# The fp32r products of a two-block transformer kernel read and written from the last column to the first

## The chip, the cores and the metric

The kernel runs on one core of one Trainium2 chip. The metric is the device time of one launch in microseconds: 969.95 us, the median of 3 runs (969.51 to 970.71).

## The reference

Two blocks run one after the other on one sequence of 256 tokens of width 1024, all in fp32.

```python
x = x + gated_branch_mixer(rmsnorm(x), ...)          # w_in 1024 x 6144, conv, pool, short conv, w_o
x = x + memory_cross_attention(rmsnorm(x), rmsnorm(mem), ...)
x = x + hierarchical_moe(rmsnorm(x), ...)            # 16 experts of 256, top 2 within one of 4 groups
x = rmsnorm(x)
# second block
mixed = concat(axial_gqa_attention(...), hgrn2_group(...)) @ w_out   # after h @ w_in
x = x + rmsnorm_2(mixed)
x = x + rmsnorm_2(memory_cross_attention_2(...))
x = x + rmsnorm_2(conv_ffn(...))                     # d_ff 2816, a conv of 3 taps along the tokens
```

## The kernel before

The activations lie turned, as [128 partitions, 8 tiles, 256 tokens], so that one product has 128 weights columns as its stationary operand and 256 tokens as its moving columns. The weights come from HBM as a stream of chunks; each chunk is two halves of 128 x 1024 floats (512 KB), and SyncE loads the halves in the order of use into six buffers `raw`.

Most halves are split: ScalarE rounds a half to fp32r (`wh`, line 1689), VectorE subtracts it from the raw half and keeps the rest (`wl`, line 2191). Four slots hold such pairs. An activation is split in the same way (`xh`, `xl`, or `yh`, `yl`). `three` (line 739) then issues three fp32r products for one fp32 product: high by high, high by low, low by high. It calls `matmul` (line 723), a helper through which TensorE issues all products but its transposes. Some halves are "native": they are used from `raw` as plain fp32, without a split. A product whose operands are plain fp32 shows in the trace as two matmuls and two weight loads; an fp32r product shows as one of each. The trace prints both as f32.

Which operand moves, and how many columns it has:

- `project`, `columns`, `project_two`, `two_units`, `project_mix_two`, and `columns` within `steps` (line 1329): weights stationary, 256 tokens moving (`xh`, `xl`, `yh`, `yl`).
- `project_rows` (line 761): activations stationary, 256 weight columns moving.
- the branch products of the mixer (`cy_h`, `ay_h` and their low parts): 256 tokens moving.
- the experts, `up_and_gate` (line 1249) and `expert_down` (line 1278): 512 weight columns moving. `down` of the last feed-forward (line 1342) likewise.
- `gather_other` (line 1213): 384 columns of a one-hot matrix moving, and 128 in the gather before it; `turn_x` (line 1175): 128 columns of an identity; `scatter` (line 1297): 256 columns of `back`.

A PSUM bank holds 512 floats per partition, so one product fills a bank or a contiguous half or quarter of it. All outputs of this kernel run forwards with step one. Units of one bank each go round over banks 0 to 3; VectorE or ScalarE takes a unit when the semaphore `half_done` of its last product has come, and the product that uses the bank again waits for `unit_free` or `act_free` in `free_bank`.

One group of plain fp32 products reads its moving columns in an order other than one run: `level` (line 1422), the gated scan of the second block. Its moving operand comes from `by_side` (line 420), with `G` = 1024:

```python
def by_side(x, start, n, h):
    return view(x[:, start:start + 1], (2 * h, n // (2 * h)), (G + h, 2), (1, h))
```

At level i the helper's h is 2 to the power i - 1. So level 1 reads single floats, jumping by 1025 forwards and 1023 back in turn; level 2 reads two neighbouring floats between jumps, level 3 four, and so on. Level 8 reads 128 columns in one run. Each level has two heads pairs, of 4 products each, 16 matmuls in the trace. All of them write contiguous quarters of a bank.

The order of the work is written out by hand. Each engine has its own program, and they meet at semaphores alone.

Of the kernel before, what the change touches and what calls it, by code (L numbers as in the profile page):

```python
# [31 lines left out]
F32R = mybir.dt.float32r  # L32
# [173 lines left out]
def build(nc, stream, xt_in, memt_in, mem2t_in, small_in, const_in, mask_in, router_in, moe_in, gain_in, out_rows):  # L206
    ctx = ExitStack()
    with ctx:
# [511 lines left out]
        def _(pe):  # L720
            units = UnitCount()

            def matmul(out, w, x, start, stop, **kw):
                return nc.tensor.matmul(out, w, x, start=start, stop=stop, **kw)  # L724

            def wait_raw(c):
# [12 lines left out]
            def three(out, a_h, a_l, b_h, b_l, start, stop, **kw):  # L739

                matmul(out, a_h, b_h, start, False, **kw)
                matmul(out, a_h, b_l, False, False, **kw)
                return matmul(out, a_l, b_h, False, stop, **kw)
# [2533 lines left out]
```

## Time and profile before

| | before |
|---|---|
| median of 3 runs | 969.95 us |
| span of the profiled execution | 967.3 us |
| time around the span (median less span) | 2.65 us |
| TensorE busy | 953.8 us, 99% |
| weight loads busy | 879.5 us, 91% |
| VectorE busy | 758.7 us, 78% |
| ScalarE busy | 526.8 us, 54% |
| DMA, mean over the span | 184 GB/s |
| mean granted TensorE clock | 0.998 |

The span runs from the first to the last instruction of one profiled execution; no time of the whole launch is given for that execution alone, so the median of the runs stands for it. A matmul's duration in the trace covers its way through the array, and the next one starts before it has ended. What a matmul costs in a dense stream is the distance from its start to the start of the next, not its duration.

### The profile page before, as it was taken

The page shows a single profiled execution, that of the slowest core. Times are in us where ns is not written, and L with a number is a line of the kernel's source. Part 1 is how long each engine was busy: PE and PEld are TensorE (multiplying, and loading weights), DVE is VectorE, ACT ScalarE, POOL GpSimd, SP SyncE. Part 2 cuts the span into 40 slices and gives each one's busy share as a digit, 9 for nine tenths or more (in the row PEclk, how much of TensorE's full clock was granted, in tenths as well). Part 3 has the DMA queues.
Part 4 walks back from the last instruction along what each step waited for, and adds up shares of the span by engine and source line. Part 5 has one row for each costly group of instructions (what it writes and reads, how often), then busy time and mean ns, then how long its engine had stood idle before and what let it go on. Part 6 is the DMA issues. An engine that isn't in the chain of part 4 may idle for free.

```text
span 967.3 us, 16826 instructions
## 1 busy us (share of the span) xinstructions
PE 953.8 (99%) x6616; PEld 879.5 (91%) x6618; DVE 758.7 (78%) x1145; ACT 526.8 (54%) x762; POOL 41.2 (4%) x42
## 2 busy tenths in 40 slices
PE   9999999999999999999999999999999999999997
PEld 6999999999999988888889999987999898999996
DVE  5699999899757887788869788866484479787876
ACT  4445545734443766677754546553564565555554
POOL 0002002000102000000001000000100120000000
PEclk9999999999999999999999999999999999999999
DMA  8945655365530787977963534123362256555541
GB/s 298 344 162 178 214 173 201 105 219 197 174 122 1 258 279 271 322 280 284 321 249 131 175 127 165 37 88 118 122 217 89 87 197 218 179 198 187 184 163 43
DMA packets 49602, 178.34 MB, mean 184 GB/s; under 512 B 5632, under 2 KB 5888, under 8 KB 49280
## 3 DMA queue, kind: packets, MB, share of 16 engines
q1 hardware_dynamic: 47952, 172.51, 51.7%
q10 hardware_dynamic: 1584, 4.92, 1.4%
q8 instruction: 45, 0.74, 0.3%
q14 instruction: 21, 0.17, 0.1%
HBM read 176.36 MB, written 1.05 MB: 183 GB/s over the span
## 4 chain that ended last, share of the span: by engine, by line
PE 90%; DVE 7%; DMA 1%; ACT 1%; issue 1%; DVEq 0%; SPq 0%; ACTq 0%
PE psum L724 89%; DVE wl L2191 2%; DVE work L2191 1%; DVE memn L2191 1%; PE psum L966 1%; DMA xT<-x_t_in 1%; DMA raw<-stream_in 1%; PE psum L1274 0%; DVE work L3040 0%; ACT wh L1689 0%; DVE xl L2229 0%; DVE rstd L2219 0%; DVE ypair L2315 0%; DVE xh L2224 0%; DVE work L3103 0%
## 5 line engine op out<-in xcount | busy, mean ns | idle before, releaser
L1689 ACT CAST wh<-raw 128x1024 fp32r<-128x1024 f32 x302 | 313.8, 1050 | 281.7 <-PE psum L724 262.8
L2191 DVE TENSOR_TENSOR wl<-raw,wh 128x1024 fp32r<-128x1024 f32 x302 | 362.4, 1234 | 64.6 <-ACT wh L1689 61.7
L724 PE MATMUL psum<-xh,wh 128*128 128x256 f32 x1024 | 289.0, 282 | 1.9 <-DVE wl L2191 1.6
L724 PE MATMUL psum<-xl,wh 128*128 128x256 f32 x1024 | 285.7, 279 | 0.0
L724 PE MATMUL psum<-xh,wl 128*128 128x256 f32 x1024 | 285.6, 279 | 0.0
L724 PEld LDWEIGHTS psum<-xh,wh 128*128 128x128 f32 x1024 | 192.5, 188 | 5.0 <-DVE wl L2191 2.1
L724 PEld LDWEIGHTS psum<-xl,wh 128*128 128x128 f32 x1024 | 192.5, 188 | 0.6
L724 PEld LDWEIGHTS psum<-xh,wl 128*128 128x128 f32 x1024 | 192.5, 188 | 0.0
L724 PE MATMUL psum<-wh,slots 128*128 128x512 f32 x320 | 101.6, 391 | 0.0
L724 PE MATMUL psum<-yh,wh 128*128 128x256 f32 x256 | 72.0, 281 | 0.5 <-DVE wl L2191 0.5
L724 PE MATMUL psum<-yl,wh 128*128 128x256 f32 x256 | 71.5, 279 | 0.0
L724 PE MATMUL psum<-yh,wl 128*128 128x256 f32 x256 | 71.4, 279 | 0.0
L724 PEld LDWEIGHTS psum<-wh,slots 128*128 128x128 f32 x320 | 60.1, 188 | 12.4
L724 PE MATMUL psum<-wl,slots 128*128 128x512 f32 x160 | 62.3, 389 | 0.0
L2191 DVE TENSOR_TENSOR work<-psum,rstd 128x512 f32<-128x512 f32 x38 | 26.0, 690 | 40.0 <-PE psum L724 39.8
L2315 DVE SCALAR_TENSOR_TENSOR ypair<-work,small,ypair 128x256 f32<-128x256 f32 x120 | 52.0, 502 | 0.0
L2146 POOL TENSOR_TENSOR sq<-sq 128x512 f32<-128x512 f32 x18 | 26.9, 1494 | 536.5 <-ACT sq L1616 536.2
L724 PEld LDWEIGHTS psum<-yh,wh 128*128 128x128 f32 x256 | 48.1, 188 | 1.6 <-issue 1.2
L724 PEld LDWEIGHTS psum<-yl,wh 128*128 128x128 f32 x256 | 48.1, 188 | 0.0
L724 PEld LDWEIGHTS psum<-yh,wl 128*128 128x128 f32 x256 | 48.1, 188 | 0.0
L724 PE MATMUL psum<-memn,raw 128*128 128x256 f32 x160 | 37.6, 383 | 0.0
L3040 DVE SCALAR_TENSOR_TENSOR work<-work,small 128x256 f32<-128x256 f32 x88 | 36.7, 480 | 0.7 <-ACT work L1616 0.7
(289 smaller groups left out, 1508.9 us busy)
## 6 DMA issues: line engine op xcount, KB each, us to landing
raw<-stream_in SPq DMA_DIRECT2D x325, 512.0 KB, 4.6
memn<-mem_t_in ACTq DMA_DIRECT2D x2, 1024.0 KB, 11.0
out_rows<-work SPq DMA_DIRECT2D x4, 256.0 KB, 2.2
const<-const_in ACTq DMA_DIRECT2D x1, 581.0 KB, 5.2
xT<-x_t_in SPq DMA_DIRECT2D x2, 256.0 KB, 4.7
xT<-x_t_in ACTq DMA_DIRECT2D x2, 256.0 KB, 5.5
raw<-stream_in SPq DMA_DIRECT2D x2, 256.0 KB, 5.4
mask<-mask_in ACTq DMA_DIRECT2D x1, 512.0 KB, 15.6
```

The costliest lines, as they stand in the source:

```text
L724: return nc.tensor.matmul(out, w, x, start=start, stop=stop, **kw)
L966: last = nc.tensor.transpose(psum[:, u % UNITS, m * T + t * P:m * T + (t + 1) * P], probs[:, (base + h) % 4, t, m * P:(m + 1) * P], ident)
L1689: nc.scalar.copy(wh[:, SLOT[c], :], raw[:, c % RAW, :]).then_inc(hi_ready, 1)
L2146: nc.gpsimd.tensor_tensor(sq[:, 0:2, :], sq[:, 0:2, :], sq[:, 2 * m:2 * m + 2, :], ALU.add).then_inc(sq_added, 1)
L2191: return v.tensor_tensor(out, a, b, op)
L2315: ins = v.scalar_tensor_tensor(aacc[:, c, :], x, sm("conv_w", 4 * j + c), aacc[:, c, :], ALU.mult, ALU.add)
L3040: v.scalar_tensor_tensor(fconv[:, f % 2, j, :], upad2[:, f % 2, j, tap:tap + T], w, fconv[:, f % 2, j, :], ALU.mult, ALU.add).then_inc(fco ...
```

## The change

`matmul` turns the access patterns of its output and of its moving operand round when the moving operand is fp32r: each innermost dimension starts at its last element and steps by minus one. The stationary operand is as before. Column j of the moving operand is still written to column j of the bank, so what is summed where stays the same. Plain fp32 and bf16 products, transposes, all other engines, all semaphores and the number of instructions are as before.

```diff
+            def backwards(ap):
+
+                step, n = ap.ap[-1]
+                return bass.AP(ap.tensor, ap.offset + (n - 1) * step, [*ap.ap[:-1], [-step, n]])
+
             def matmul(out, w, x, start, stop, **kw):
+                if x.dtype == F32R:
+                    out, x = backwards(out), backwards(x)
                 return nc.tensor.matmul(out, w, x, start=start, stop=stop, **kw)
```

## Rows read from the trace of the kernel before

**Rows 1.** The page: busy us of each engine, and the granted clock in 40 slices

```profile
PE 953.8 (99%) x6616; PEld 879.5 (91%) x6618; DVE 758.7 (78%) x1145; ACT 526.8 (54%) x762; POOL 41.2 (4%) x42
PEclk9999999999999999999999999999999999999999
```

**Rows 2.** The page: the chain that ended last, by engine and by line

```profile
PE 90%; DVE 7%; DMA 1%; ACT 1%; issue 1%; DVEq 0%; SPq 0%; ACTq 0%
```

**Rows 3.** Timeline (start, us, engine, line, what), TensorE, fp32r of 256 columns

```profile
99.76 0.28 PE L724 MATMUL psum<-xl,wh 128*128 128x256 f32 x1
...
100.93 0.28 PE L724 MATMUL psum<-xh,wl 128*128 128x256 f32 x1
```

**Rows 4.** Timeline, TensorE, fp32r of 512 columns in an expert

```profile
419.98 0.39 PE L724 MATMUL psum<-wl,hid_h 128*128 128x512 f32 x1
...
421.56 0.39 PE L724 MATMUL psum<-wh,hid_l 128*128 128x512 f32 x1
```

**Rows 5.** Timeline, TensorE, fp32r of 128 columns in the turn

```profile
312.77 0.27 PE L724 MATMUL psum<-ident_r,xh 128*128 128x128 f32 x1
...
313.32 0.27 PE L724 MATMUL psum<-ident_r,xl 128*128 128x128 f32 x1
```

**Rows 6.** Groups of matmuls by form (busy us, mean ns; idle before), TensorE

```profile
L724 PE MATMUL psum<-xh,wh 128*128 128x256 f32 x1024 | 289.0, 282 | 1.9 <-DVE wl L2191 1.6 <-DVE xl L2229 0.2
L724 PE MATMUL psum<-yh,wh 128*128 128x256 f32 x256 | 72.0, 281 | 0.5 <-DVE wl L2191 0.5
L724 PE MATMUL psum<-wh,xh 128*128 128x256 f32 x96 | 27.5, 286 | 0.3 <-DVE wl L2191 0.3
L724 PE MATMUL psum<-cy_h,wh 128*128 128x256 f32 x32 | 9.3, 290 | 0.0
L724 PE MATMUL psum<-back,slots 128*128 128x256 f32 x64 | 7.6, 279 | 0.0
L724 PE MATMUL psum<-xh,router_h 128*20 128x256 f32 x8 | 2.4, 302 | 0.0
```

**Rows 7.** The same view: fp32r of 512, 384 and 128 columns

```profile
L724 PE MATMUL psum<-wh,slots 128*128 128x512 f32 x320 | 101.6, 391 | 0.0
L724 PE MATMUL psum<-wl,slots 128*128 128x512 f32 x160 | 62.3, 389 | 0.0
L724 PE MATMUL psum<-wh,hid_h 128*128 128x512 f32 x80 | 32.6, 408 | 0.0
L724 PE MATMUL psum<-wh,act_h 128*128 128x512 f32 x88 | 22.7, 394 | 0.0
L724 PE MATMUL psum<-slot_of,turn_h 128*128 128x384 f32 x16 | 4.4, 353 | 0.0
L724 PE MATMUL psum<-slot_of,turn_h 128*128 128x128 f32 x16 | 2.7, 292 | 0.0
L724 PE MATMUL psum<-ident_r,xh 128*128 128x128 f32 x16 | 4.2, 303 | 0.0
```

**Rows 8.** Timeline, TensorE, plain fp32: levels 1, 2, 3 and 8

```profile
598.76 2.79 PE L724 MATMUL psum<-ypair,sq 128*128 128x128 f32 x16
...
607.04 2.09 PE L724 MATMUL psum<-ypair,sq 128*128 128x128 f32 x16
...
614.57 1.95 PE L724 MATMUL psum<-ypair,sq 128*128 128x128 f32 x16
...
647.85 1.95 PE L724 MATMUL psum<-ypair,work 128*128 128x128 f32 x16
```

**Rows 9.** Timeline, TensorE, plain fp32 of 256 columns in one run

```profile
654.70 3.62 PE L724 MATMUL psum<-ypair,work 128*128 128x256 f32 x16
```

**Rows 10.** One tile's instructions (duration ns min/median/max, first and last start): `ypair`

```profile
L724 PE MATMUL psum<-ypair,sq x112: 272/275/334, 598.8 to 643.8; 128*128 128x128 f32 x112
L724 PE MATMUL psum<-ypair,work x32: 273/327/379, 647.9 to 657.9; 128*128 128x128 f32 x16, 128*128 128x256 f32 x16
```

## The prediction

> **What bounds the kernel now.** I read the page's busy line first. The reader is to see in it that TensorE works 953.8 us of a 967.3 us span, which leaves 13.5 us idle, and that its clock stands at the top digit in all forty slices [rows 1], so the full level of 2.4 GHz. The chain of waits says the same from the other end: 90% of what ended last is TensorE's own work, 7% VectorE's [rows 2]. Busy time can't say what one product costs, so I went on to the timeline for distances between starts. Ten fp32r products of 256 columns lie 1.17 us apart from first to last, 117 ns each [rows 3]. Seven steps of 512 columns take 1.58 us, 226 ns each [rows 4]. Five of 128 columns take 0.55 us, 110 ns each [rows 5].
>
> From 256 to 512 columns a product grows by 109 ns, which is 0.426 ns a column: one column per tick of the full clock, with about 8 ns over. At 128 columns this pace would give 54 + 8 = 62 ns, but the step is 110. The other thing that each product needs there is a weight load of its own, so I take 110 ns as the price of a load, and the column stream as the bound from 256 columns up. The two are close: at 256 columns the stream wins by 7 ns.
>
> **How much work the change touches.** The groups by form give the counts. Of 256 columns: 3 x 1024 with `xh`, `xl` moving, 3 x 256 with `yh`, `yl`, 3 x 96 and 3 x 32 with weights moving (the 32 are `yh`, `yl` in rows), 6 x 32 of the mixer's branches, 64 of the scatter, 3 x 8 of the router; the first of each pattern stands there [rows 6]. They add up to 3072 + 768 + 288 + 96 + 192 + 64 + 24 = 4504. Of 512 columns: 320 + 160 + 3 x 80 + 3 x 88 = 984. Of 384 columns 2 x 16, and of 128 columns 2 x 16 for the gather and 2 x 16 for the turn [rows 7]. In all 5584 of 6616 matmuls. Their share of the time is 4504 x 117 = 527 us, 984 x 226 = 222 us, and about 5 + 7 us for the rest: 761 us, most of the span. No engine hides any of it, so every nanosecond added to each product counts 5584 times, 5.6 us. Against it stand at most the 13.5 us of idle time, in which a slower TensorE would no longer wait.
>
> **Part by part.** *Instructions, loads, waits, DMAs.* The change adds and moves none: the same 5584 products with the same weights, the same semaphores on the same last products. Cost 0.
>
> *When results come.* A bank's reader waits for the end of the last product, whatever the order within it, and no reader looks at a part of a product. Cost 0.
>
> *Reading the moving columns backwards.* No row shows a step of minus one. The nearest rows are the scan's levels. With 16 matmuls each, and one matmul's own duration of 0.275 us taken off [rows 10], one step is (2.79 - 0.275) / 15 = 168 ns at level 1, (2.09 - 0.275) / 15 = 121 ns at level 2, and 112 ns at level 3 and at level 8 [rows 8]. Level 1 reads every float from another place than the one before, level 2 two neighbours, level 3 four, level 8 one run. Four neighbours between jumps, half of these jumps going 1023 floats back, cost nothing beside the load's 110 ns; single ones cost 56 ns a matmul. So the cost follows how many neighbours are taken together, and backward jumps are not dear in themselves. Read backwards, a run of 256 floats is still neighbours throughout. The lower end is 0. The upper end is that the reader profits from neighbours only going upwards, and every column costs what level 1 pays. There a plain fp32 matmul of 256 columns steps by (3.62 - 0.379) / 15 = 216 ns [rows 9, 10], 0.84 ns a column, so it spends two ticks on each; either it reads a column twice, and one lone read costs 168 / 256 = 0.66 ns, or once, and it costs 1.31 ns. For 256 and 512 columns that is 168 and 336 ns, or 336 and 672. The addition is 51 x 4504 + 110 x 984 = 338 us, or 219 x 4504 + 446 x 984 = 1425 us. Why 0: a backward run is nearer to level 3 and level 8 than to level 1.
>
> The Trainium skill ("Advanced Engine Details and Errata", SBUF Cachelines) says that a read port needs at least two hits on a 16-byte line to hide the memory's latency. By that rule a backward run, four hits to a line, costs nothing; the trace agrees, with 121 ns at two neighbours against 168 at one.
>
> *Writing the bank backwards.* Here no row varies anything: all outputs are forward runs, the levels' too. From below, a gain is bounded by the load: 117 - 110 = 7 ns a product of 256 columns and 226 - 218 = 8 ns of 512, 31 + 8 = 39 us, if the order had anything to do with those nanoseconds. From above, the writer takes one float at a time where it now takes more, at two ticks for a column: 109 ns more per 256 columns, 218 per 512, 164 per 384, and 7 per 128 (117 against the load's 110). I take 0, by the read side: that is the one place where rows show how the engine treats an order other than a single run, and there it asks for neighbours and not for a direction. It is the weaker half of the forecast.
>
> *A start-up price.* The first column now comes from the far end. Rows bound this by level 2, whose matmuls take 9 ns more than level 3's: 0 to 9 ns a product, 0 to 52 us. I take 0.
>
> **The sum.** 967.3 + 0 is the span, and 2.65 us lie around it, so 969.95; I say 970.0 us.
>
> **The rivals.**
>
> *A, the other side: the writer halves its pace.* Place: TensorE's way into the bank. It decides from the point where a column written below its neighbour isn't joined with it, so that a column takes two ticks, 0.85 ns. Price: 109 x 4504 = 491, 218 x 984 = 215, 164 x 32 = 5 and 7 x 64 = 0.4: 711 us. Some of the idle 13.5 us goes, since weights would be ready long before: 1668 to 1681, say 1675 us. For it: at 2.35 floats a nanosecond and partition with a sum to be formed at each, something must be taken together [rows 3, 4], and plain fp32 at two ticks a column [rows 9] shows that the slower pace exists. Against it: taking two neighbours together works as well from above if the hardware compares places.
>
> The Trainium skill speaks for this rival ("Advanced Engine Details and Errata", PSUM Cachelines): lines there hold two fp32 values and "Any non-contiguous AP significantly slows down matmuls". It does not say whether a run downwards counts as contiguous, and its next line, that every two consecutive elements should be contiguous, could be met by a backward pair. No run here shows it. If it counts as non-contiguous, the time is A's.
>
> *B: the reader loses its neighbours*, with level 1's price as worked out: 1308 us, or 2395 us if a plain fp32 matmul reads each column once. For it: level 1. Against it: levels 2 and 3.
>
> *C: a small price at each product's start or turn*, 1 to 9 ns: 976 to 1022 us. For it: the 8 ns over the column pace come from somewhere, and level 2's 9 ns show that small prices exist. Against it: nothing in the rows ties them to the direction.
>
> *D: the products take another form.* If a backward fp32r product were run as plain fp32, there would be two matmuls of 216 ns for each 117: (432 - 117) x 4504 = 1419 us more, and twice 431 (216 + 0.84 x 256) less 226, 636 x 984 = 626 us: about 3015. Nor need the change do anything: a pattern that is turned round again on its way to the chip gives exactly my time.
>
> *E: faster*, down to 930 us, by the bound above. Nothing in the rows suggests it.
>
> **How the numbers follow.** No change 0.49; A 0.26; C 0.12; B 0.06; D's slow form 0.03; E 0.04. Less than 0.2%, 1.9 us or a third of a nanosecond per product, can't be told from no change here. So faster 0.04, same 0.49, slower 0.47. The likeliest case has a range of its own of 968 to 972 us. With C it holds 0.61, so the range must go on to A: 967 to 1685 us, which holds about 0.9, B's lower price with it, and leaves out B's upper one, D and E. Its width is one unknown, the write side; between 1025 and 1300 us I expect nothing.
>
> **What would show it.** Right: the steps of 256, 512 and 128 columns still 117, 226 and 110 ns, and 6616 matmuls. For A: 226, about 444 and about 117 ns; the 128-column step is the finest mark, since only a doubled pace just passes the load. For B: 168 or 336 ns at 256, with 128 columns at 110 if a lone read costs 0.66 ns and at 168 if it costs 1.31. For C: all three a few ns longer, the 128-column one too only if the price also delays the load. For D: the count of matmuls rises to some 12,200. The plain fp32 rows (112 ns at level 8, 216 ns at 256 columns) should stand still in all cases, and if TensorE slows, ScalarE's and VectorE's waits for it grow while DMA's rate falls, and none of that costs more. The forecast is wrong if the writer or the reader knows a direction.

## The result and the profile after

The changed kernel takes 977.6 us (median of 4 runs, 977.55 to 977.66) against 970.3 us before (4 runs, 969.51 to 971.07): a ratio of 1.0078, 95% interval 1.0063 to 1.0092, so 6 to 9 us slower. The profiled run took 977.63 us with a span of 975.8 us.

The page after (busy us of each engine, granted clock) and its chain by engine:

```profile
PE 963.7 (99%) x6616; PEld 884.2 (91%) x6618; DVE 758.8 (78%) x1145; ACT 526.5 (54%) x762; POOL 41.0 (4%) x42
PEclk9999999999999999999999999999999999999999
PE 91%; DVE 6%; ACT 1%; issue 1%; DMA 0%; DVEq 0%; ACTq 0%
```

Against [rows 1, 2]: the same number of instructions, the same busy time on every engine but TensorE, the clock at its full level throughout. TensorE alone has more, 963.7 for 953.8 us. Busy time overstates it; the steps say what each product costs. The timeline of TensorE after, in the stretches that answer to [rows 3, 4, 5], first and last of each run:

```profile
100.05 0.28 PE L731 MATMUL psum<-xl,wh 128*128 128x256 f32 x1
...
101.23 0.28 PE L731 MATMUL psum<-xh,wl 128*128 128x256 f32 x1
...
426.09 0.40 PE L731 MATMUL psum<-wh,hid_l 128*128 128x512 f32 x1
...
427.96 0.40 PE L731 MATMUL psum<-wl,hid_h 128*128 128x512 f32 x1
...
314.19 0.28 PE L731 MATMUL psum<-ident_r,xl 128*128 128x128 f32 x1
...
314.86 0.27 PE L731 MATMUL psum<-ident_r,xl 128*128 128x128 f32 x1
```

Ten steps of 256 columns take 1.18 us for 1.17, eight of 512 take 1.87 us (234 ns for 226), six of 128 take 0.67 us (112 ns). Over many products, from the start times of both traces: 3043 steps of `xh` and `xl` have a mean of 117.80 ns for 116.76, 476 steps of the products with `slots` 233.3 for 227.1, and the 24 undisturbed steps of the turn 111.7 for 111.6. Set side by side product by product, the 982 regular steps of 512 columns are 5.44 us longer in sum and 4307 of 256 are 3.64 us longer; the rest gives 0.6 us back. That is the 8.5 us between the two spans (975.8 and 967.3). It is 1.2 us more than the medians differ. The granted clock accounts for that: the profiled execution of before had 0.998, and the 15 of its 48 executions beside the experiments that had 0.998 took 968.7 to 970.0 us (median 969.0), while the 29 with 0.995 or 0.996 took 969.5 to 971.9. All four of the changed kernel had 0.998 or 0.999. At a like clock the change costs some 8.5 us.

Plain fp32 does not move. Levels 1, 2, 3 and 8 after, against [rows 8]:

```profile
604.72 2.79 PE L731 MATMUL psum<-ypair,sq 128*128 128x128 f32 x16
...
613.00 2.08 PE L731 MATMUL psum<-ypair,sq 128*128 128x128 f32 x16
...
620.57 1.95 PE L731 MATMUL psum<-ypair,sq 128*128 128x128 f32 x16
...
653.86 1.95 PE L731 MATMUL psum<-ypair,work 128*128 128x128 f32 x16
```

So the price is on the fp32r products alone, it is small, it is zero at 128 columns, and it is about six times as large at 512 as at 256. Not every product pays it: 371 steps between the 256-column products that the trace names `wh,xh`, `wl,yh` and the like fell from 118.3 to 117.8 ns.

### The profile page after: what moved, and what is told of

The parts are those of the page before. It is cut to its first block, busy times and chain, and to the rows that moved or that the text cites. A ratio compares the mean times of both kernels' runs of the same rounds, so it can differ in the third digit from the quotient of the medians.

```text
span 975.8 us, 16826 instructions
## 1 busy us (share of the span) xinstructions
PE 963.7 (99%) x6616; PEld 884.2 (91%) x6618; DVE 758.8 (78%) x1145; ACT 526.5 (54%) x762; POOL 41.0 (4%) x42
## 4 chain that ended last, share of the span: by engine, by line
PE 91%; DVE 6%; ACT 1%; issue 1%; DMA 0%; DVEq 0%; ACTq 0%
PE psum L731 90%; DVE wl L2198 2%; DVE work L2198 1%; DVE memn L2198 1%; PE psum L973 1%; DMA raw<-stream_in 0%; PE psum L1281 0%; DVE work L3047 0%; ACT wh L1696 0%; DVE xl L2236 0%; DVE rstd L2226 0%; DVE ypair L2322 0%; DVE xh L2231 0%; DVE work L3110 0%; DVE yl L2198 0%
## 5 line engine op out<-in xcount | busy, mean ns | idle before, releaser
L731 PE MATMUL psum<-xh,wl 128*128 128x256 f32 x1024 | 288.7, 282 | 0.0
L731 PE MATMUL psum<-wh,slots 128*128 128x512 f32 x320 | 103.9, 398 | 0.0
```

## The experiments

Four kinds: parts of the change, streams of products by themselves, a moved operand, and other orders in the whole kernel. Six theories stand in the expectations, three from the start and three that came up on the way:

- W: the bank takes a backward run worse.
- R: the backward read meets the weight load beside it.
- S: each product pays at its start, since its first column comes from the far end.
- A (not the prediction's rival A): the moving read alone depends on its order and on where it starts, whatever the weights do.
- P: the price belongs to the order in which places of 16 bytes, four floats each, are read.
- N: the price belongs to neighbouring floats read downwards.

**Read or write, and which width.** Three kernels change one or two lines of `matmul`, here against the changed kernel:

```diff
-                if x.dtype == F32R:
+                if x.dtype == F32R and x.ap[-1][1] == 512:
-                    out, x = backwards(out), backwards(x)
+                    x = backwards(x)        # read512; write512: out = backwards(out); only512: both
```

> Only the 984 products of 512 columns run backwards; the same results. From the steps, 984 x 6.6 ns = 6.5 us above the kernel before, so 976.8 us and a ratio of 1.0067. If the additions of the two kinds don't add up (theory: a slower expert stage merely moves waits), less than 4 us.

> Only the products of 512 columns read backwards and write forwards, so each lands turned round in its bank and the result differs. Theory R: +6.5 us and a step of 233.3 ns. Theory W: the time of before and a step of 226.7. Theory S: +6.5 us.

> Only the products of 512 columns write backwards and read forwards, so each lands turned round in its bank and the result differs. Theory R: the time of before. Theory W: +6.5 us and a step of 233.3 ns. Theory S: either.

Measured: only512 974.5 us, 1.0044 [1.0031, 1.0058]. read512 976.5 us, 1.0058 [1.0044, 1.0072]. write512 969.8 us, 1.000 [0.9989, 1.001]; before was 970.4 us beside all three. The largest group of 512 columns by form (busy us, mean ns), in read512 and then in write512, whose mean duration follows the step:

```profile
L731 PE MATMUL psum<-wh,slots 128*128 128x512 f32 x320 | 103.9, 398 | 0.0
```

```profile
L731 PE MATMUL psum<-wh,slots 128*128 128x512 f32 x320 | 101.6, 391 | 0.0
```

391 ns stands in the kernel before [rows 7]. So at 512 columns the whole price is in the read. Writing a bank backwards costs nothing that can be measured there: theory W is out, and with it rival A of the prediction. The times of only512 and read512 differ by 2 us with the same 512-column steps (both +5.4 us in sum, for the 6.5 expected). The difference is one of the clock. In the profiled execution of read512 the granted clock stood at half, the 1.2 GHz level, for some 3.4 us in two places, in that of only512 in neither. The windows view (stretch, its length, then busy us and instructions of TensorE, weight loads, VectorE, ScalarE and GpSimd, the granted clock, DMA share, GB/s), first read512, then only512:

```profile
564.00:567.20 3.20, 3.20 (x17) 3.20 (x17) 2.66 (x7) 0.00 (x0) 0.00 (x0) 0.50 0.75 279
775.60:778.80 3.20, 3.07 (x7) 2.52 (x8) 3.10 (x8) 1.79 (x4) 0.00 (x0) 0.50 0.00 0
```

```profile
564.00:567.20 3.20, 3.20 (x29) 3.20 (x29) 2.41 (x6) 1.05 (x1) 0.00 (x0) 1.00 0.76 289
```

Before the two dips TensorE had been busy for 22.9 of 23 us and for 24.4 of 25 us. Two stretches of 3.4 us at half speed cost at most 3.4 us together, an estimate from these rows; the spans differ by 2.6. The two executions of read512 with a clock of 0.998 or more took 974.7 and 975.3 us, the five of only512 974.0 to 975.4.

> Only the 4600 products of 128, 256 and 384 columns run backwards; the same results. Theory R, by the steps of 117.75 against 116.65 ns at 256 columns: 4504 x 1.1 = 5 us at most, less what the shifts of single places take back; 3 to 4 us, so 974 us and a ratio of 1.003 to 1.004. Theory S, a price for each product: hidden at 256 columns, so the time of before.

```diff
-                if x.dtype == F32R:
+                if x.dtype == F32R and x.ap[-1][1] < 512:
```

Measured (upto384): 973.9 us against 970.7, 1.0037 [1.0023, 1.005]. The two widths add up: 1.0044 x 1.0037 = 1.0081, for 1.0078 in the changed kernel.

**Products by themselves.** A small kernel runs nothing but streams of 24 products. A shift is the distance in floats of the moving operand from a 512-byte line on which the weights start. The code, cut:

```python
for name, n, off, rd, wr in STREAMS:
    for i in range(24):
        k = i % 8
        x = mv[:, off + (k % per) * n:off + (k % per + 1) * n]   # turned if rd
        matmul(psum[:, 0, 0:n], wts[:, k * P:(k + 1) * P], x, ...)  # out turned if wr
```

> A kernel of its own that computes nothing of the reference: 46 streams of 24 fp32r products each, nothing beside them on any other engine, a bf16 product between streams. First 128, 256, 384 and 512 columns, each in four orders: both forwards, read backwards, write backwards, both backwards. Then eight shifts of the moving operand against the 512-byte lines of the weights, at 256 and 512 columns, forwards and backwards. In the kernels the step was 226.7 ns forwards and 233.3 backwards at 512 columns, 116.7 and 117.9 at 256, 110 both ways at 128. Theory R (the backward read meets the weight load that runs beside it): read backwards alone has the whole 6.7 ns, write backwards alone 0, and the shift moves the step in either order. Theory W (the bank takes a backward run worse): write backwards alone has the 6.7 ns, read alone 0, and shifts do nothing. Theory S (a price per product when its first column comes from the far end): the addition is equal from 256 to 512 columns, so the 1.2 ns at 256 would be hidden, and at 384 some 4 to 7 ns show.

The timeline of streams, last 21 products (20 steps) of the four orders at 512 columns: both forwards, read backwards, write backwards, both backwards.

```profile
59.08 4.94 PE L81 MATMUL psum<-mv,wts 128*128 128x512 f32 x21
...
64.79 5.07 PE L81 MATMUL psum<-mv,wts 128*128 128x512 f32 x21
...
70.61 4.95 PE L81 MATMUL psum<-mv,wts 128*128 128x512 f32 x21
...
76.33 5.06 PE L81 MATMUL psum<-mv,wts 128*128 128x512 f32 x21
```

Less one duration of 0.39 or 0.40 us, 20 steps take 4.55 and 4.67 us. From the start times (mean of 20 steps, ns):

| columns, shift in floats | forwards | read backwards | write backwards | both |
|---|---|---|---|---|
| 128, 0 | 111.7 | 111.7 | 111.65 | 111.65 |
| 256, 8 | 116.65 | 117.75 | 116.85 | 117.75 |
| 384, 8 | 176.65 | 175.55 | 173.35 | 180.0 |
| 512, 0 | 227.7 | 233.35 | 228.25 | 233.3 |

No other engine works here and no data is loaded, and still the kernel's numbers come out within 1 ns: it is TensorE's own matter. Theory S asks for an equal price from 256 to 512; at 384 the price has no fixed sign, so S is out as it was put. At 384 columns the order of the writes moves the step too, by -3.3 and +4.5 ns, so writing backwards is free only where the table says so, at 128, 256 and 512 columns; the kernel has 32 products of 384. The shifts were the surprise: forwards at 512 columns 227.7 ns at shift 0, 233.3 at 2, 231.7 at 4, 228.9 at 16, 232.6 at 32 and 96, 227.8 at 64, 236.7 at 124. Both backwards it stands near one value, 233.3 at 0, 4, 16, 64 and 124, and 235.6 to 236.7 at 2, 32 and 96. The forward step is not a floor but depends on where the operand starts, and so does the sign of the price: at 124 backwards is 3.3 ns faster, and at 256 columns and shift 0 it takes 118.35 ns for 119.75.

Each stream ran once, and one that stands in two of these small kernels doesn't always repeat: 512 columns forwards at shift 0 gave 227.7 and 226.65 ns, 256 forwards at 0 gave 119.75 and 119.45, 256 backwards at 48 gave 120.0 and 117.95. What is smaller than that, these streams don't show.

> A kernel of its own that computes nothing of the reference: 54 streams of 24 fp32r products with nothing beside them, writes forwards. After the first run theory W is gone; left are R (the moving read and the weight load of the next product get in each other's way, by where their addresses stand to each other) and A (the moving read alone depends on its order and on its own start within 256 bytes). First the weight operand is one column, repeated, so that its load stays in one place: under R the order and the 3 to 10 ns go, and forwards and backwards are equal at 512 columns; under A it stays 227 against 233. Then both operands are shifted together by 32 and 16 floats: under R the step at shift 32/32 is that of 0/0 (227.7 forwards, 233.3 backwards), under A that of 0/32 (232.6 and 236.7). Weights shifted alone by 32: R says 232.6 or so, A 227.7. Then a moving operand of one repeated column: under R a step without any extra (about 217), and the like under A. Last, eight more shifts at both widths and both orders: R says that the backward order has a shift at which it is as fast as forwards, 227 or less.

The new lines, against the kernel of streams (cut):

```diff
+                    w = wts[:, woff + k * P:woff + (k + 1) * P]
+                    w = wts[:, woff:woff + 1].to_broadcast([P, P])     # one column, repeated
+                    x = mv[:, off:off + 1].to_broadcast([P, n])        # one column, repeated
```

The timeline of weights, 21 products of 512 columns each: weights of one repeated column, forwards and backwards; both operands shifted by 32, forwards; weights alone shifted by 32, forwards; moving operand one repeated column.

```profile
55.13 5.03 PE L89 MATMUL psum<-mv,wts 128*128 128x512 f32 x21
...
60.92 5.06 PE L89 MATMUL psum<-mv,wts 128*128 128x512 f32 x21
...
66.74 4.94 PE L89 MATMUL psum<-mv,wts 128*128 128x512 f32 x21
...
78.28 5.06 PE L89 MATMUL psum<-mv,wts 128*128 128x512 f32 x21
...
113.09 4.75 PE L89 MATMUL psum<-mv,wts 128*128 128x512 f32 x21
```

By steps: 231.65, 233.35, 227.7, 233.35 and 218.6 ns. Three readings. The forward step does depend on the two operands together: 227.7 when both move by 32, 233.35 when the weights alone do, as R says; theory A, by which the weights' place does nothing, is out. The backward step hardly does: 233.35 with the weights in one place, 233.35 with either shift of the weights, and 233.3 to 233.35 at all eight further shifts, where R wanted one with 227. It rose by 2 to 3 ns at some shifts of the first run, where the writes ran backwards too, and was nowhere below 233.3. With the weights in one place R wanted both orders equal. They came within 1.7 ns, but because the forward step rose to 231.65, not because the backward one fell. The same holds for the further shifts: forwards took 233.45 ns at 8 and 233.35 at 48 and 56, as much as backwards. So R explains the forward differences, and the price at a given place is the distance from a forward step that moves to a backward one that hardly does. And a moving operand that stays in one place takes 218.6 ns, 112.0 at 256 columns, less than either order.

> A kernel of its own that computes nothing of the reference: 48 streams of 24 products, all written forwards. At 512 and 256 columns the 227 / 233 ns is taken apart: groups of r neighbours, each group read upwards with the groups going down (r = 2, 4, 16, 64), and each group downwards with the groups going up (r = 4, 16, 64). If the price belongs to neighbouring floats read downwards, groups downwards cost 233 at every r and groups upwards 227. If it belongs to the order of places 16 bytes apart, it is the other way round: r = 4 upwards within a descending run costs 233, r = 4 downwards within an ascending one 227. Then 16 or 4 floats read over and over: if moving on to new places is what costs at all, 218 ns in either order, as with one column repeated. Then weights of 32 columns instead of 128 with 512 moving columns, at shifts 0, 8 and 32: if forward steps depend on the shift because a weight load runs beside, its share falls by the shorter load and the three shifts close up; theory A keeps 227, 233, 233. Then plain fp32 (216 ns per matmul) and bf16, both orders: if there is slack at two ticks a column, plain fp32 shows nothing. Last, shifts around 48 at 256 columns forwards: 113 to 115 ns, with 111.7 as the floor that the load sets.

The new lines, `pattern` taking a start and then a step and a count per dimension (cut):

```diff
+                        if kind == 'fb':    # groups of r upwards, the groups from last to first
+                            x = pattern(n - r, (-r, n // r), (1, r))
+                        elif kind == 'bf':  # groups of r downwards, the groups from first to last
+                            x = pattern(r - 1, (r, n // r), (-1, r))
+                        elif kind == 'loop':  # the same r floats over and over
+                            x = pattern(0, (0, n // r), (1, r))
```

The timeline of patterns, 21 products of 512 columns each: forwards; backwards; groups of 4 upwards going down; groups of 4 downwards going up; groups of 16 downwards going up; 4 floats over and over.

```profile
17.83 4.92 PE L102 MATMUL psum<-mv,wts 128*128 128x512 f32 x21
...
23.52 5.06 PE L102 MATMUL psum<-mv,wts 128*128 128x512 f32 x21
...
29.36 5.07 PE L102 MATMUL psum<-mv,wts 128*128 128x512 f32 x21
...
35.18 4.95 PE L102 MATMUL psum<-mv,wts 128*128 128x512 f32 x21
...
58.36 5.77 PE L102 MATMUL psum<-mv,wts 128*128 128x512 f32 x21
...
82.72 4.70 PE L102 MATMUL psum<-mv,wts 128*128 128x512 f32 x21
```

| order of the 512 columns | step, ns |
|---|---|
| 4 floats over and over | 215.8 |
| forwards | 226.65 |
| groups of 64 upwards, going down | 227.7 |
| groups of 4 downwards, going up | 228.25 |
| backwards; groups of 2, 4 or 16 upwards, going down; groups of 64 downwards, going up | 233.3 to 233.35 |
| 16 floats over and over, upwards; the same downwards | 241.7; 240.0 |
| groups of 16 downwards, going up | 266.65 |

This takes the direction apart. Within four neighbours, 16 bytes, the order is nearly free. What costs is the order in which such places follow each other, and it isn't only downwards that is dear: four places down and then on up is by far the worst, and groups of 64 floats, 256 bytes, going down are as good as forwards. Staying among four places is dearer than moving on (241.7 ns), so it isn't the way through memory as such that costs. Theory S is out here for good: groups of 64 going down start at the far end and pay 1 ns, groups of 16 downwards start near the front and pay 40. What is left is theory P. It is what different parts of a memory that need time between two reads would give; no run shows the parts themselves.

P has its clear prices at 512 columns. At 256 columns and the same shift of 0 the orders that cost 233 ns above take 117.75 to 118.35 ns, and forwards takes 119.45; of the orders that read every float only groups of 16 downwards stand out, with 133.3. The 1 ns that the kernel pays at 256 columns belongs to its shift of 8.

Weights of 32 columns for 128 change the forward steps (231.65, 226.65 and 230.75 ns at shifts 0, 8 and 32, where 128 columns gave 226.65, 233.45 and 232.6) and not the backward ones, 233.35 at all three. The three shifts did not close up, as R wanted, nor did they keep their values, as A did; a load a quarter as wide takes nothing off the backward step. A read direction costs nothing with the other two types: the same stretch of plain fp32 forwards and backwards, and bf16 of 512 columns forwards,

```profile
181.37 9.88 PE L102 MATMUL psum<-mvf,wtf 128*128 128x256 f32 x45
...
191.94 9.88 PE L102 MATMUL psum<-mvf,wtf 128*128 128x256 f32 x45
...
202.52 4.70 PE L102 MATMUL psum<-mvb,wtb 128*128 128x512 bf16 x21
```

have steps of 215.84 ns per plain fp32 matmul in either order, and 215.80 and 215.85 for bf16 forwards and backwards. Plain fp32 takes 0.84 ns for a column of 4 bytes, bf16 0.42 ns for one of 2 bytes; fp32r asks for 4 bytes in 0.44. That the higher rate is what makes the order count fits all three; no run varies it alone.

The Trainium skill ("Advanced Engine Details and Errata", SBUF Cachelines) says that further reads of the same 16-byte line run at full performance. By that rule alone groups of 4, of 16 and the whole backward run would cost the same, each with four hits to a line; they take 228, 267 and 233 ns. The measurement decides: the hits are not enough, the order of the lines counts too.

**The placement in the kernel.** One constant of both kernels is changed:

```diff
-        X_AT = WORK + 8
+        X_AT = WORK + 48
```

> The kernel before, all orders forwards, with the activations' halves (xh, xl, yh, yl) 48 floats past a 512-byte line and not 8. In the streams alone the step of 256 columns was 113.35 ns at 48 and 116.65 at 8. If the placement acts in the kernel as in the streams, 3 x 1024 + 3 x 256 products save 3.3 ns each, 12.7 us: 957.5 us. Products that move wh and wl stand at 16 to the activations then (118.0 for 118.4), so no change there. If the kernel's other engines are what sets the steps, the time of before.

> The changed kernel, all fp32r products backwards, with the same placement of 48 floats. Streams alone gave 120.0 ns backwards at 48 against 117.75 at 8: 3840 x 2.25 = 8.6 us above the changed kernel, 986 us. Then the direction costs 28 us at one placement and 7 at another, and it is no fixed price. If the direction has a fixed price of its own (theory A), about 957.5 + 7 = 965 us.

Measured: shift48 966.8 us against 970.4, 0.996 [0.9947, 0.9973]; faster than the kernel before by 3.6 us, not by the 12.7 I had worked out. The profiled spans, both at a clock of 0.998, differ by 1.9 us (965.4 and 967.3), so part of the 3.6 may be the clock's. back_shift48 978.4 us, 1.0092 [1.0079, 1.0105], for 986 expected: the 120.0 ns per step behind the 986 was 117.95 when the stream ran again, and the kernel's `xh` and `xl` steps have 117.8 at either placement. The 965 us of a fixed price (theory A) did not come. Two stretches of shift48 show why the gain is small:

```profile
100.04 0.28 PE L724 MATMUL psum<-xh,wh 128*128 128x256 f32 x1
...
100.98 0.28 PE L724 MATMUL psum<-xh,wl 128*128 128x256 f32 x1
...
130.03 0.28 PE L724 MATMUL psum<-xh,wl 128*128 128x256 f32 x1
...
130.94 0.28 PE L724 MATMUL psum<-xl,wh 128*128 128x256 f32 x1
```

Eight steps take 0.94 us in the first (117.5 ns) and 0.91 us in the second (113.8 ns). The streams' 113.4 ns is reached in about a third of the products; the mean of all 3040 is 116.3 for 116.8 before. A stream keeps one rhythm, a kernel falls into either. What picks it is open. The direction costs 11.6 us at this placement and 7.3 at the other by the medians, 10.8 and 8.5 by the profiled spans at a like clock: it has no fixed price, for the forward order moves and the backward one hardly does.

**Other orders in the whole kernel.** `backwards` is replaced, for output and moving operand alike:

```diff
-                return bass.AP(ap.tensor, ap.offset + (n - 1) * step, [*ap.ap[:-1], [-step, n]])
+                start, dims = n - r, ([-r * step, n // r], [step, r])      # groups4, r = 4
+                start, dims = r - 1, ([r * step, n // r], [-step, r])      # within4, r = 4; within16, r = 16
+                return bass.AP(ap.tensor, ap.offset + start * step, [*ap.ap[:-1], *dims])
```

> All fp32r products read and write groups of four neighbouring columns upwards, the groups themselves from last to first; the same results. Theory P (the price belongs to the order in which places 16 bytes apart are read): the steps of the changed kernel, 233.3 at 512 columns and 117.8 at 256, and its time, 977.6 us. Theory N (neighbouring floats read downwards are what costs): the time of before.

> All fp32r products read and write each group of four columns downwards, the groups upwards; the same results. Every float is taken in another order than before, but the places 16 bytes apart come upwards. Theory P: 226.7 and 116.7 ns, 970 to 972 us (in the streams this order had a few longer steps, 228.3 on the mean at 512: at most 984 x 1.6 = 1.6 us). Theory N: 977 us or more.

> As the last, with groups of sixteen: four places of 16 bytes downwards, then on upwards. The streams gave 266.7 ns at 512 columns and 133.3 at 256. Theory P carried over to the kernel: 984 x 40 = 39 us and 4504 x 16.7 = 75 us more, 1085 us. If the streams alone don't speak for the kernel with its other engines at work, anything near 980 us. Theory N: no more than the changed kernel, 978 us, since the share of neighbours read downwards is nearly the same.

Measured, with before at 970.1 us: groups4 977.8 us, 1.0084 [1.007, 1.0098]. within4 970.3 us, 1.000 [0.9991, 1.0009]. within16 1075.3 us, 1.1088 [1.1071, 1.1105], for 1085 expected. Rows of an expert in within16:

```profile
440.07 0.43 PE L733 MATMUL psum<-wh,hid_h 128*128 128x512 f32 x1
...
441.40 0.43 PE L733 MATMUL psum<-wh,hid_l 128*128 128x512 f32 x1
```

Five steps in 1.33 us, 266 ns, as in the streams. Theory P holds on all three in the kernel with its other engines at work: every float in another order for nothing, 16-byte places in another order for 7.7 us, and for 105 us in the worst one tried. The steps of groups4 are those of the changed kernel to 0.02 ns (233.3 at 512 columns, 117.8 at 256). Theory N, that neighbours read downwards cost, is out.

## Why the prediction was right and where not

- **The time.** 977.6 us lies in the range of 967 to 1685. That is the width of the range and not its aim: the likeliest case, no change at 968 to 972 us, did not come, the steps that would have shown it right (117, 226) did not stay, and by its last line the forecast is wrong if the reader knows a direction, which it does. "Slower" had 0.47, most of it for a mechanism that isn't there. The 2.65 us around the span was too much: every execution that has both figures shows 1.8 to 1.9. The span of 967.3 belongs to a faster launch than the median, one of some 969.2.
- **That the step sets the time, and nothing hides it.** Right: the sum over the steps is the difference of the spans, and every other engine's busy time stood still.
- **Instructions, loads, waits, moment of the results.** Cost 0 foretold, and the same 6616 matmuls, 6618 weight loads and 16826 instructions were there; nothing in the two traces asks for more.
- **Writing the bank backwards.** The value 0 was right (write512, 1.000), though I called it the weaker half. Rival A, the halved writer at 1675 us and 0.26, was wrong, and it alone had stretched the range.
- **Reading the moving columns backwards.** This step failed, with the value 0 for a term that measured 7.3 us by the medians and 8.5 by the spans: some 5.5 ns for each of 984 products of 512 columns and 0.85 for each of 4504 of 256. I priced it by the levels, and these are plain fp32, at two ticks a column [rows 9] and 128 columns wide, where even fp32r pays nothing. In the streams plain fp32 reads backwards at 215.84 ns as it does forwards, while fp32r goes from 227 to 233. The levels were the right place for what a lone float costs and the wrong one for a price this small.
- **The 8 ns over the column pace** were named under rival C, and then nothing was made of them. They were the trace of it: within one 16-byte place the step is 215.8 to 218.6 ns, forwards 226.65, so forward reads already pay 8 to 11 ns for going from place to place, and the order can raise that.
- **Neighbours as the only measure.** The prediction read level 2, 121 ns for the 168 of level 1, as a sign that two neighbours are enough. Level 3 has 112, so they were not quite, and four neighbours to a 16-byte place are no promise either, as the 233 ns of the backward run show.
- **Rival C** had the right size, 976 to 1022 us, and the wrong mechanism. A price at the start would not grow with the width; measured were 0, 1.0 and 6.2 ns at 128, 256 and 512 columns (the last in products that move `slots`), and of the orders that start at the far end one pays only 1 ns (227.7).
- **Rivals B, D and E** are out: no lone reads (234 ns, not 336), no other form (6616 matmuls), not faster. E had a small true core: placement alone, with all orders forwards, took 3.6 us off.

## What to carry to other kernels

Where TensorE is the bound and its fp32r stream runs at one column per tick, look at the distance between starts and compare it with the columns' pace: what lies over it depends on the order in which 16-byte places are read and on where the moving operand starts against the weights, and a shift of one buffer can be worth up to half as much as this change (3.6 and 7.3 us by the medians). A price of 1 ns is 5 us with 5,000 products, so take it from rows of the same operand type and pace; a slower form can show zero. Streams of one kind found the cause of each effect here, but their best case (113.4 ns) came only in a third of the kernel's products, and one stream gave 120.0 ns once and 117.95 the next time: repeat a stream before pricing a kernel by it. Where effects are under 1%, compare executions with the same granted clock; here 0.002 to 0.003 of mean clock went with 2 us.

## What the runs showed that was not expected

- Reading fp32r in groups of 16 floats downwards costs 266.7 ns per 512 columns and 133.3 per 256, against 226.65 and 119.45 forwards at the same shift, though every 16-byte place is read once and in whole; in the kernel 105 us.
- The backward kernel repeats better than the forward one: 977.55 to 977.66 us in 4 runs, where before ranges from 968.7 to 971.6 over 15 runs beside the last experiments. The runs of before differ in their granted clock, 0.995 to 0.998, those of the backward kernel don't (0.998 and 0.999); groups4 has 0.997 to 0.999. Why the clock dips in the one and not in the other is open. Within one execution, too, the 512-column steps of the backward kernel are steadier: 96% are 233 or 234 ns, while those of before range from 226 to 236.
- Forward steps depend on weights and moving operand together (227.7 ns with both shifted by 32 floats, 233.35 with one), so the place of one of TensorE's two reads acts on the step of the other. The Trainium skill ("TensorE: Matmul & The Clock Gate", Step-by-step: what each phase is for) has it that the port for the weights takes no read bandwidth from the running product. With fp32r here, moving the weights alone makes a step of 227 ns one of 233, and the measurement decides.
